# Gate tiles and scan steps between attention half steps, and an output projection in two passes, in a two-layer hybrid decoder trunk

## What was changed

The tile loop stops before the gate tiles; their 16 column pieces and all scan steps go between the first attention half steps, and the gate leaves PSUM by a plain copy. All Ln, Exp and Silu work of the two norms and of the gate stands behind the last half step. The first two weight loads of the output projection hold attention rows of four output tiles, the next two the other rows of these tiles; the first pass waits for attention only. Further: the order of the first loads and the split of the modulation groups between TensorE and VectorE; `shifted` ahead of `high` in layer 1; the last gate is multiplied into the expert results by VectorE, where ScalarE copied them, and no longer in `combine`.

```diff
-LANDED_BEFORE = 2 * [2 + (G_FFN - G_IN) // 2] + 2 * [2] + 2 * [G_END - G_FFN] + (RING - 6) * [0]
+BY_PE = (0, 2, 5)
+FILL_BANK = (4, 6)
+OUT_BANK = (0, 1, 3, 4, 0, 1, 0, 1)
         def by_pe(g):
-            return g < G_IN and g % 2 == 1
+            return g in BY_PE
# SyncE, loads
+                out = raw[:, g % 2, 0:width]
+                for first in T_OUT:
+                    if first <= g < first + 4:
+                        w, half = (g - first) % 2, (g - first) // 2
+                        at += 2 * w - (g - first)
+                        src = w8[at:at + 2, :, half * 4 * P:half * 4 * P + 4 * P].rearrange("t p c -> p t c")
+                        out = out.rearrange("p (t c) -> p t c", t=2)
-            load_ada(0)
-            load_ada(1)
-            sp.dma_start(cst[:], consts).then_inc(sem("cst_in"), 16)
-            load_ada(2)
-            load_ada(3)
+            sp.dma_start(cst[:, N_CONST - 9:], consts[:, N_CONST - 9:]).then_inc(sem("pos_in"), 16)
+            for g in range(G_IN - 1):
+                load_ada(g)
+            sp.dma_start(cst[:, 0:N_CONST - 9], consts[:, 0:N_CONST - 9]).then_inc(sem("cst_in"), 16)
             sp.dma_start(x[:], xT.rearrange("(c p) s -> p c s", p=P)).then_inc(sem("x_in"), 16)
+            load_ada(G_IN - 1)
             load_tile(0)
             load_tile(1)
-            for g in range(4, G_IN):
-                load_ada(g)
# TensorE
-            pe.wait_ge(sem("cst_in"), 16)
-                    for g in range(4):
+                    for g in BY_PE:
+                        ada_sum(g)
+                    pe.wait_ge(sem("cst_in"), 16)
+                    for g in (1, 3):
                         ada_sum(g)
                     for k in range(DC):
                         square_sum(0, k)
-                    for g in (5, 7, 4, 6):
+                    for g in (4, 6, 7):
                         ada_sum(g)
-                middle[16] = [lambda: scan_step(0)]
-                after[16].insert(0, lambda: scan_step(1))
-                middle[17] = [lambda: scan_step(2)]
-                after[17] = [lambda: scan_step(3)]
-                for t in range(N_IN_TILES):
+                for t in range(I_FILL):
-                pe.wait_ge(sem("roped"), 5 * v)
+                def gate_tile(js):
+                    for j in js:
+                        t, k = I_FILL + j // DC, j % DC
...
+                        pe.matmul(o, w_hi, hhi[:, k, :], start=(k == 0), stop=False)
+                        pe.matmul(o, w_hi, hlo[:, k, :], start=False, stop=False)
+                        ins = pe.matmul(o, w_lo, hhi[:, k, :], start=False, stop=(k == DC - 1))
+                if layer == 0:
+                    for g in range(G_IN, G_GATE):
+                        ada_sum(g)
+                scan_step(0)
+                gate_tile(range(0, 3))
+                rotate(3)
+                gate_tile(range(3, 5))
                 scores(0)
+                gate_tile(range(5, 6))
                 scores(1)
+                gate_tile(range(6, 8))
+                pieces = {0: (8, 10), 1: (10, 12), 2: (12, 13), 3: (13, 14), 4: (14, 15), 5: (15, 16)}
                 for i in range(STEPS):
                     if i + 2 < STEPS:
                         scores(i + 2)
                     probs_turned(i)
                     if i:
                         attend(i - 1)
-                    if i in (0, 2, 4):
-                        scan_step(4 + i // 2)
-                    if i == 1:
-                        conv_sum(CY, "taps_done", "cmean_done")
-                    if i == 3:
-                        conv_sum(UT, "csq_ready", "cvar_done")
-                    if i == 6:
-                        pe.wait_ge(sem("crms_ready"), v)
+                    if i < 6:
+                        scan_step(i + 1)
+                        gate_tile(range(*pieces[i]))
+                    if i == 7:
                         outputs()
                     if i == 9:
                         output_sums()
+                    if i == 11:
+                        conv_sum(CY, "taps_done", "csum_done")
                 attend(STEPS - 1)
+                conv_sum(UT, "csq_ready", "csum_done")
+                def out_half(w, n, high):
+                    if n % 2 == 0:
+                        pe.wait_ge(sem("lo_ready"), T_OUT[layer] + w + 1)
+                    for k in range(4):
+                        at = n % 2 * 4 * P + k * P
+                        w_hi, w_lo = whi[:, w % 2, at:at + P], wlo[:, w % 2, at:at + P]
+                        o, r = ps[:, OUT_BANK[n], :], (4 if high else 0) + k
+                        pe.matmul(o, w_hi, hhi[:, r, :], start=(not high and k == 0), stop=False)
+                        pe.matmul(o, w_hi, hlo[:, r, :], start=False, stop=False)
+                        ins = pe.matmul(o, w_lo, hhi[:, r, :], start=False, stop=(high and k == 3))
...
-                pe.wait_ge(sem("ylo_ready"), 6 * v - 1)
-                part(T_OUT[layer], 0, 0, hhi, hlo, 0, range(4, 8), True, False)
                 out_turned(3)
-                part(T_OUT[layer] + 1, 1, 1, hhi, hlo, 0, range(4, 8), True, False)
+                pe.wait_ge(sem("ylo_ready"), 6 * v - 2)
+                for w in range(2):
+                    out_half(w, 2 * w, False)
+                    out_half(w, 2 * w + 1, False)
                 pe.wait_ge(sem("ylo_ready"), 6 * v)
+                for w in range(2, DC):
+                    if w < 4:
+                        out_half(w, 2 * w - 4, True)
+                        out_half(w, 2 * w - 3, True)
+                    else:
+                        tile(T_OUT[layer] + w, w % 2, w % 2, hhi, hlo, 0, DC, True, True)
                     first_slots()
+                    pe.wait_ge(sem("mod_ready"), 8)
+                    feature_row(mod[:, 88:96], 6)
-                    feature_row(mod[:, 88:96])
# ScalarE
-            rms(0)
             for g in range(2):
                 split(g)
+            rms(0)
-                    act.activation(tile_of(ORDER[t]), ps[:, t % 2, :], ACT.Silu if t >= I_DZ else ACT.Copy)
+                    act.activation(tile_of(ORDER[t]), ps[:, bank, :], ACT.Copy)
                     turned(i)
-                    if i == 4:
-                        act.wait_ge(sem("cvar_done"), v)
-                        mark(act.activation(rstd[:], ps[:, 6, :], ACT.Ln, scale=1.0 / 256, bias=C("eps")), "act_step")
-                        act.activation(rstd[:], rstd[:], ACT.Exp, scale=-0.5).then_inc(sem("crms_ready"), 1)
...
+                    if i == 3:
+                        split(T_OUT[layer])
+                    if i == 5:
+                        act.wait_ge(sem("tile_done"), T_IN[layer] + I_FILL + 2)
+                        copied(I_FILL + 1)
...
+                    if i == 8:
+                        split(T_OUT[layer] + 1)
                     if i == 10:
                         act.wait_ge(sem("oss_done"), v)
...
+                        act.activation(ORMS, ps[:, 6:8, :].rearrange("p b n -> p (b n)"), ACT.Copy)\
+                            .then_inc(sem("osq_ready"), 1)
+                    if i == 13:
+                        act.wait_ge(sem("cxc_ready"), v)
+                        act.activation(UT, CY, ACT.Square).then_inc(sem("csq_ready"), 1)
+                act.wait_ge(sem("osq_ready"), 2 * v)
+                mark(act.activation(ORMS, ORMS, ACT.Ln, scale=1.0 / 64, bias=C("eps")), "act_step")
+                act.wait_ge(sem("csum_done"), 2 * v)
+                mark(act.activation(rstd[:], ps[:, 6, :], ACT.Ln, scale=1.0 / 256, bias=C("eps")), "act_step")
                 attended(3)
+                act.activation(rstd[:], rstd[:], ACT.Exp, scale=-0.5).then_inc(sem("crms_ready"), 1)
+                act.activation(ORMS, ORMS, ACT.Exp, scale=-0.5).then_inc(sem("orms_ready"), 1)
+                act.activation(ZT, ZT, ACT.Silu).then_inc(sem("orms_ready"), 1)
+                act.wait_ge(sem("cn_ready"), v)
+                for n in range(2):
+                    ins = act.activation(side(CY, n), side(CY, n), ACT.Silu,
+                                         scale=PR("lng", layer * 2 + n), bias=PR("lnb", layer * 2 + n))
+                mark(ins, "act_step")
+                act.activation(hhi[:, 6:8, :], CY.rearrange("p (a s) -> p a s", a=2), ACT.Copy).then_inc(sem("yhi_ready"), 1)
+                act.wait_ge(sem("yd_ready"), v)
+                act.activation(hhi[:, 4:6, :], YD.rearrange("p (a s) -> p a s", a=2), ACT.Copy).then_inc(sem("yhi_ready"), 1)
+                shifted(s)
                 if layer == 1:
                     for q in range(2):
                         high(q)
-                shifted(s)
-                    def results(b):
-                        act.wait_ge(sem("tilem_done"), NT * b + NT)
...
-                        act.activation(yb[:, b % 2, :], ps[:, 6:8, :].rearrange("p b n -> p (b n)"), ACT.Copy)\
-                            .then_inc(sem("y_ready"), 1)
# VectorE
```

(147 more changed lines are left out.)

137 lines of the change are left out of this document (57 added, 80 removed).

## What the kernel has to compute

```python
def token_mixer(h, ...):
    proj = h @ w_in                  # aq ak av | dq dk dv db da dz | cv
    y_attn = swa_attention(rope(q), rope(k), v, sinks)        # window 128, blocks of 128, 8 heads, 2 kv heads
    qkv = silu(causal_dwconv(dq dk dv, taps=4))
    o = gated_delta_rule(l2norm(q), l2norm(k), v, g, beta)    # chunks of 64, a scan over 8 states
    y_dn = o * rsqrt(mean(o * o) + EPS) * dn_norm_g * silu(dz)
    u = causal_dwconv(ca * sigmoid(cb), cv_dw_w) + cv_dw_b    # 31 taps
    y_cv = silu(layernorm(u, cv_ln_g, cv_ln_b))
    return concatenate([y_attn, y_dn, y_cv]) @ w_out

for l in range(2):
    mod = einsum('bd,kde->kbe', silu(c), ada_w[l]) + ada_b[l]  # sh1 sc1 gt1, sh2 sc2 gt2
    x = x + gt1 * token_mixer(rmsnorm(x) * (1 + sc1) + sh1, ...)
    h = rmsnorm(x) * (1 + sc2) + sh2
    f = swiglu(h) if l == 0 else moe_top2_of_8(h)
    x = x + gt2 * f
return rmsnorm(x, final_norm_g)
```

## Where the time went without the edit

| what | value |
|---|---|
| median of three runs | 1679.3 us (1677.83 to 1679.94) |
| profiled execution | 1681.04 us, span 1679.1 us |
| busy share of the span | TensorE 93%, VectorE 70%, ScalarE 49%, GpSimd 3% |
| chain that ended last | TensorE 86%, VectorE 6%, ScalarE 4%, issue 2%, DMA 1% |
| layer 0: mixer, output projection | 54 to 314 us, 314 to 370 us |
| layer 1: mixer, output projection | about 785 to 1025 us, 1025 to 1071 us |
| expert blocks, end | 1112 to 1638 us, 1638 to 1679 us |

### Profiler output for the unedited kernel

One profiled execution on the slowest core, in us unless ns is written; L12 is line 12 of the kernel. 1 busy time (PEld: TensorE's weight loads), 2 busy tenths in 40 slices (PEclk: granted clock), 3 DMA queues, 4 the chain that ended last, 5 costly groups with the idle time before them and its releaser, 6 DMA issues.

```text
span 1679.1 us, 22303 instructions
## 1 busy us (share of the span) xinstructions
PE 1558.0 (93%) x8892; PEld 1228.6 (73%) x8892; DVE 1182.2 (70%) x1384; ACT 820.3 (49%) x954; POOL 58.1 (3%) x49
## 2 busy tenths in 40 slices
PE   6999988988999999998999889789999999999993
PEld 4767856766888888885678557478888888888882
DVE  4677885486666665545568854568888888888884
ACT  2354226424222222124542264457777777777765
POOL 6300000000000000000000000020000000000001
PEclk9799988798999999999999888899999999999996
DMA  8352220063555555431111101669999999999964
GB/s 329 101 208 94 89 101 1 33 243 99 177 180 183 182 181 179 143 142 50 64 52 52 51 1 38 221 226 400 391 381 390 391 394 392 382 385 397 392 253 163
DMA packets 93575, 341.37 MB, mean 203 GB/s; under 512 B 9888, under 2 KB 13984, under 8 KB 90784
## 3 DMA queue, kind: packets, MB, share of 16 engines
q1 hardware_dynamic: 91168, 331.56, 54.5%
q0 software_dynamic: 2304, 8.39, 1.4%
HBM read 317.89 MB, written 22.02 MB: 202 GB/s over the span
## 4 chain that ended last, share of the span: by engine, by line
PE 86%; DVE 6%; ACT 4%; issue 2%; DMA 1%; SPq 0%; POOL 0%; DVEq 0%; ACTq 0%; POOLq 0%
PE ps L609 36%; PE ps L1132 10%; PE ps L1130 10%; PE ps L1131 10%; DVE scr L1595 3%; PE ps L573 1%; PE ps L937 1%; PE ps L580 1%; PE ps L911 1%; PE ps L587 1%; DVE scr L1592 1%; PE ps L764 1%; PE ps L756 1%; PE ps L622 1%; DMA cst<-in_consts 1%
## 5 line engine op out<-in xcount | busy, mean ns | idle before, releaser
L609 PE MATMUL ps<-hhi,whi 128*128 128x512 f32 x720 | 299.8, 416 | 2.4 <-ACT sg L1456 2.4
L1592 DVE TENSOR_TENSOR wlm<-rawm,hlo 128x2048 fp32r<-128x2048 f32 x120 | 274.8, 2290 | 36.3 <-ACT hlo L1229 34.6
L1173 ACT ACTIVATE whi<-raw 128x1024 fp32r<-128x1024 f32 (+1 forms) x114 | 125.6, 1104 | 348.3 <-PE ps L609 327.7
L609 PE MATMUL ps<-hhi,wlo 128*128 128x512 f32 x720 | 285.9, 397 | 0.0
L609 PE MATMUL ps<-hlo,whi 128*128 128x512 f32 x720 | 285.0, 396 | 0.0
L1229 ACT ACTIVATE hlo<-rawm 128x2048 fp32r<-128x2048 f32 x120 | 230.0, 1917 | 79.3 <-PE ps L1132 75.4
L1602 DVE TENSOR_TENSOR wlo<-raw,whi 128x1024 fp32r<-128x1024 f32 (+1 forms) x114 | 147.3, 1293 | 151.1 <-ACT whi L1173 149.2
L1131 PE MATMUL ps<-wlm,xgh 128*128 128x512 f32 x480 | 187.7, 391 | 0.0
L609 PEld LDWEIGHTS ps<-hhi,whi 128*128 128x128 f32 x720 | 136.6, 190 | 47.1 <-issue 14.3
L609 PEld LDWEIGHTS ps<-hhi,wlo 128*128 128x128 f32 x720 | 136.4, 189 | 34.4
L609 PEld LDWEIGHTS ps<-hlo,whi 128*128 128x128 f32 x720 | 136.7, 190 | 31.7 <-issue 2.6
(11 more groups left out here) (316 smaller groups left out, 2447.3 us busy)
## 6 DMA issues: line engine op xcount, KB each, us to landing
rawm<-in_wm SPq DMA_DIRECT2D x360, 512.0 KB, 7.3
raw<-in_w SPq DMA_DIRECT2D x98, 512.0 KB, 3.6
adah<-in_ada SPq DMA_DIRECT2D x56, 512.0 KB, 4.4
scr<-in_ada SPq DMA_DIRECT2D x20, 1024.0 KB, 6.7
raw<-in_w SPq DMA_DIRECT2D x16, 704.0 KB, 4.1
xs<-scr SPq DMA_DIRECT2D x15, 512.0 KB, 5.4
ys<-yb SPq DMA_DIRECT2D x15, 512.0 KB, 8.8
xg<-xs SPq DMA_DIRECT2D x14, 512.0 KB, 7.0
```

Source lines behind the costliest of these rows:

```text
L609: ins = pe.matmul(ps[:, b, :], a, r[:, k0 + k, :], start=(start and first and k == ks[0] and n == 0), stop=(stop and last and k == ks[-1] ...
L1173: act.activation(whi[:, slot, 0:width], raw[:, slot, 0:width], ACT.Copy).then_inc(sem("hi_ready"), 1)
L1592: return dve.tensor_tensor(out, a, b, op)
```

## Measured

New time over old: 0.9966, so close to no change.

| | median | ratio to before (95%) |
|---|---|---|
| before | 1679.3 us (1674.68 to 1681.27) | |
| changed | 1673.76 us (1668.23 to 1676.99) | 0.9966 (0.995 to 0.9982) |

The change saves about 5.5 us where 32 us were forecast, and the time lies above the forecast range. Each kernel ran nine times.

What follows compares the result with a forecast made beforehand. The prediction took the chain of waits to bound the kernel: start, two attention-to-output stretches, router and end. Savings of 7 + 18 + 3 + 4 = 32 us gave 1647 us, 8 in 10 between 1633 and 1664.

Steps and rivals of the forecast that it cites:

- four terms: Savings along the chain of waits: start 7 us, attention stretches 18 us, router splits 3 us, end 4 us; sum 32 us.
- 9 us of 16 in each layer: Last query tiles to output projection: gate tiles (11 us) and table loads (5 us) leave the chain, saving 9 us, twice.
- 16 idle us of TensorE: Between last query tiles and output projection, TensorE has only some 16 us idle; gate tiles move into its gaps.
- The starting loads, 7 us: Kernel start: loading eight constant columns and the modulation weights first takes 7 us off the wait for first modulated activations.
- The first output pass covers the table loads: Output projection: table loads move behind the first pass, 48 matmuls, about 11 us, which should cover them.
- the wait for the last attention block: Output projection now waits for the last attention block; named among the reasons for counting 9 us of 16.
- The splits ahead of the router, 3 us: Layer 1, ahead of the router: ScalarE's two weight splits (3.60 us) leave the chain, saving 3 us.
- The end, 4 us: Kernel end: each of four combines loses one multiply of 1.24 us, saving 4 us.
- The way to be slower: Expert blocks and attention to output projection: losses there give about 1692 us; chance of slower 0.07.
- Its first part: Expert blocks: VectorE, scaling results of 15 blocks at 1.24 us each, falls behind TensorE, +19 us.
- Its second part: Interleaved pieces delay attention as much as they save; second output pass waits some 4 us per layer for Silu.

## Afterwards

### Why the prediction was wrong

The prediction said 1647 us, with 1633 to 1664 as its range, from four terms; the kernel took 1673.76 us.

**The cause.** In each layer a stretch of sixteen attention half steps lies between the last query tile of the input projection and the first matmul of the output projection. The forecast took 9 us off each; in the traces they got 2.0 and 1.2 us longer (97.5 to 99.5 us and 95.6 to 96.8 us), so they missed by 21 us. What the change won in them was lost to the order of the engines' queues. The largest part that an experiment shows: the change placed five terms of the Conformer's convolution (taps, 3.75 us on VectorE) ahead of the last state of the delta rule's scan. TensorE had, two half steps earlier in its queue, a transpose that waits for that state, so it idled for 2.75 of 6 us; its granted clock then was 0.57 in the mean of the next 16 us, in which it computes the scan's outputs, and VectorE and ScalarE stood until these were there (11.85 us on VectorE). With only these five taps moved two half steps later the kernel took 1656.84 us, 17 us less by medians and inside the forecast's range, and the two stretches fell by 4.4 and 4.9 us, 9.3 of the 21 us. With the taps left in place and 16 matmuls, whose result nothing reads, put into TensorE's wait it took 1659.68 us, and the stretches fell by 5.1 and 3.7 us: most of what the taps cost is the clock that the idle time took away, not the wait.

The Trainium skill (TensorE: Matmul & The Clock Gate, Part 1) says that "the default state is throttled, and activity releases the throttle"; the trace agrees: 1.00 up to the idle time, 0.57 in the 16 us after it, and 1.00 throughout where extra matmuls filled the idle time.

The change had also brought the scan's outputs and their reads together: TensorE, ScalarE and VectorE came to them in half steps 6, 8 and 9 before, and in 7, 7 and 8 now. With the taps moved and, besides, both reads put one half step later, the kernel took 1651.35 us, and the stretches were 17.5 of the 21 us shorter. Two smaller losses were in no run taken out. VectorE waits 3.22 us for the first sum of the Conformer's norm, and that half step takes 6.9 instead of 2.4 us. The norm's second sum (1.79 us) and the Ln of its root (0.70 us) stand on the chain ahead of the last attention block's copy, and the way from VectorE's last row maxima to the output projection takes 10.2 instead of 7.4 us in layer 1.

**The step that failed: 9 us of 16 in each layer, 18 us in all, for the gate tiles and the table loads.** It failed in two ways.

The first is a misreading. Of the 16 us that were put on the chain of waits in each layer, 11 us were four halves of the two gate tiles; the chain of the kernel before has only two of them, of 2.80 and 3.02 us in layer 1 and of 2.81 and 3.01 us in layer 0. While the first tile's two halves ran in layer 1 (929.9 to 938.2 us on TensorE), the chain went through VectorE (start us, us, what):

```profile
932.03 1.37 DVE scr L1595 x2
...
937.88 0.70 DVE scr L1592
...
944.66 3.02 PE ps L609 x12
```

The table loads, 5 us in each layer, were read rightly: the kernel before, with Identity in place of its Ln and Silu between the half steps, took 1658.71 us, and its two stretches fell by 11.6 us in all (3.5 us in layer 0, 8.1 us in layer 1).

The second is the order of the queues. The sum of busy and idle times does not say what comes out: 16 idle us of TensorE were taken as room to fill, and the forecast did not ask in which order the three queues meet the moved pieces. The gate pieces themselves are hidden where they now stand: with 46 of 48 of their matmuls left out of each layer, the stretches got 4.2 and 4.8 us longer, and TensorE's granted clock over layer 1's was 0.63 instead of 0.84. What the runs showed in the way are above all the taps ahead of the last state: one wait in TensorE's queue held back all that stood behind it, and what came next ran at 0.57 of the clock.

**The starting loads, 7 us: right in size.** The first modulated activations started 7.45 us earlier in the trace (46.87 instead of 54.32 us). What now sets their start, the load of x (26.58 us, until 33.6 us), the forecast did not name.

**The first output pass covers the table loads: right for the loads only.** The output projections took 53.2 and 45.2 us, against 55.7 and 45.4 us, and TensorE was busy for 52.66 and 45.06 us of them, so the loads beside the pass cost nothing. But the norm's second sum and the Ln of its root stand on the chain ahead of that pass, as said. The prediction also named the wait for the last attention block, but gave it no size of its own.

**The splits ahead of the router, 3 us: mis-sized.** From the last matmul of layer 1's output projection to the first expert matmul it took 40.2 instead of 41.6 us, a gain of 1.4 us. Of ScalarE's two high parts (3.60 us of the chain before) 1.90 us stay on the chain, and VectorE's two low parts that follow them (4.49 us) now stand ahead of its copy of the router's logits.

**The end, 4 us: right in size, in part by luck.** From the last expert matmul to the end it took 36.3 instead of 40.9 us. The combines and what follows them took 22.0 instead of 28.9 us, more than the four multiplies of 1.24 us that were counted, and the way to them took 14.3 instead of 12.0 us, which was not counted.

**The way to be slower.** Its first part, VectorE behind TensorE in the expert blocks, did not come: VectorE's busy time there rose from 456 to 470 us, and the blocks took 525.6 us as before (525.7 us). Its second part came in half: the moved pieces delayed attention as much as they saved, but the second output pass did not wait (TensorE is idle for 0.1 us in layer 1's projection and for 0.5 us in layer 0's).

The terms that can be read add up to 13 us in the profiled executions (1679.1 against 1666.2 us of span), but to 5.5 us by medians. The executions of the changed kernel spread from 1668.23 to 1676.99 us, and the profiled one, with a mean granted clock of 0.955, is its fastest; the others have 0.950 to 0.954. Which stage loses its clock in the longer ones was not traced and stays open. So too the 17 us of the moved taps are 8.4 us between the two profiled executions: that of the changed kernel lies 5.5 us below its median, that of the kernel with the taps moved 3.0 us above its own (four runs, 1649.35 to 1661.81 us).

What the place of the reads adds by itself stays open as well: with the reads one half step later and the taps left in place the kernel took 1665.53 us, while the trace shows one stretch 3.1 us shorter and the other 1.8 us longer.

### What to carry to other kernels

When work is moved between the steps of a pipeline, follow each queue through the new order and ask at every wait what the producer has ahead of it; put long side work where its engine would wait anyhow. Before a piece of work is counted as time won, look whether the chain of waits goes through it. Price an idle stretch of TensorE also by what it runs next, and not by its length alone: here 2.75 us of idling were followed by 16 us at 0.57 of the full clock. A sum of idle times is a bound, not a forecast.

### What the runs showed of the hardware

Sixteen useless matmuls of 512 columns (4.00 us) in each layer, put into a wait of TensorE, made the changed kernel 14 us faster by medians, and leaving 46 useful ones out of each layer made the stretches of attention half steps longer by 4 to 5 us. In both, the granted clock moved with them (0.91 and 0.63 over layer 1's stretch, 0.84 in the changed kernel).

A table load takes 1.28 us, and the next activation starts at its end. The chain of the changed kernel at a norm, Ln, load, Exp:

```profile
1070.75 0.69 ACT rstd L1234
1071.45 1.28 ACT L1235
1072.74 0.64 ACT rstd L1235
```

The Trainium skill (ScalarE: Activation LUTs, What ACT_TABLE_LOAD costs) has about 1283 ns for the load, which agrees, and a drain of about 1380 ns beside it, which these rows do not show: 0.01 us lies between Ln, load and Exp.
